# Delta rule: block inverse started from 16-row diagonal blocks, inverted by VectorE and moved by DMA

### What does this kernel compute?

```python
decay = jnp.exp(jnp.where(tril, G[..., :, None] - G[..., None, :], -jnp.inf))
kb = k * beta[..., None]
A = jnp.where(tril_strict, jnp.einsum('bhncd,bhnsd->bhncs', kb, k) * decay, 0.0)
rhs = jnp.concatenate([v * beta[..., None], kb * jnp.exp(G)[..., None]], axis=-1)
sol = lax.linalg.triangular_solve(eye + A, rhs, left_side=True, lower=True, unit_diagonal=True)
u, w = sol[..., :Dv], sol[..., Dv:]
```

### What does the change do?

- Levels 1 to 3, the initial scaling to `XT` and the transposes that gave the first `X` are removed. `X` and `XT` are instead set to zero by GpSimd and their 16-row diagonal blocks are filled in by DMA; levels 4 and 5 stay.
- A block is 16x16. There are 8 diagonal blocks in each of 16 tiles, so 128 blocks. Eight DMAs store them from `AT` to a DRAM buffer (rows of 64 bytes), one DMA loads it back with one block per partition. beta takes a like way: one store of a small table and eight loads of single values.
- VectorE inverts all 128 blocks at once by forward substitution, 15 steps of two dependent operations on at most 64 elements per partition, and writes the inverse and its transpose, scaled by beta.
- Two DMAs store these and sixteen put the blocks (rows of 64 bytes) into `X` and `XT`. All these DMAs are issued by ScalarE.
- On TensorE the second half of the z projection now stands behind the transposes of v, and the small product behind `pair_k` is gone. 29 instead of 23 small products stand ahead of the second block.

```diff
@@ -286,16 +286,25 @@
         dt_row, alog_row = small[:, 144:152], small[:, 152:160]
         g_in, beta, soft_g = small[:, 160:176], small[:, 176:192], small[:, 192:208]
         G_col, G_end, eG, root_k, tail = (small[:, 208 + 16 * i:224 + 16 * i] for i in range(5))
-        square_k, square_q, beta_k, pair_k = (small[:, 304 + 16 * i:320 + 16 * i] for i in range(4))
+        square_k, square_q, beta_k = (small[:, 304 + 16 * i:320 + 16 * i] for i in range(3))
         ea_row = small[:, 288:296]
         qT, kT, vT = cols8(10), cols8(11), cols8(12)
         q_sq, k_sq = cols8(7), cols8(8)
         k_sums, q_sums = unit(9, 0, HALF), unit(9, HALF, 2 * HALF)
         eGB, decay = probs(3), probs(4)
-        diag, pairs = probs(5), probs(8)
-        AT, qkT, N1 = probs(6), probs(7), probs(5)
-        AT_level = [probs(8), probs(9)]
-        XT, X = probs(11), probs(12)
+        B = 16
+        NB = P // B
+        diag_blocks, inverse, inverseT, inner, outer = (unit(15, 256 * i, 256 * i + 256).rearrange("p (r c) -> p r c", c=B) for i in range(5))
+        beta_block, beta_pairs = unit(15, 1280, 1280 + B), small[:, 352:368]
+        beta_dram = nc.dram_tensor("delta_beta", [P, B], F32, kind="Internal").ap()
+        block_dram, inverse_dram, inverseT_dram = (nc.dram_tensor(f"delta_{n}", [P, B * B], F32, kind="Internal").ap()
+                                                   for n in ("blocks", "inverse", "inverse_t"))
+        MOVED = {}
+        for step_name, n in (("beta_out", 1), ("beta_in", NB), ("blocks_out", NB), ("blocks_in", 1), ("inverse_out", 2), ("inverse_in", 2 * NB)):
+            MOVED[step_name] = 16 * n + max(MOVED.values(), default=0)
+        AT, qkT, N1 = probs(6), probs(7), probs(12)
+        AT_level = {4: probs(8), 5: probs(9)}
+        XT, X = probs(11), probs(5)
...
             pe.wait_ge(*after("x2_ready", 2))
-            small_products(23, 0)
+            small_products(29, 0)
             pe.wait_ge(S["conv_ready"], FT)
             pe.wait_ge(S["mod_ready"], 2)
             pe.wait_ge(S["x3_ready"], 2)
...
@@ -902,10 +909,8 @@
             def span(j):
                 return slice(j * P, (j + 1) * P)
 
-            pe.wait_ge(*after("pair_ready", 1))
             for half in range(2):
-                if half == 1:
-                    pe.wait_ge(S["mixed_a_ready"], 2)
+                pe.wait_ge(S["mixed_a_ready"], half + 1)
                 for n in range(8 * half, 8 * half + 8):
                     m = pe.matmul(ps[:, 4 + n // 4, (n % 4) * P:(n % 4 + 1) * P], kT[:, n // 2, span(n % 2)], kT[:, n // 2, span(n % 2)],
                                   start=True, stop=True)
@@ -918,45 +923,40 @@
                     m = pe.transpose(ps[:, 4 + 2 * j + h // 4, (h % 4) * P:(h % 4 + 1) * P], kT[:, h, span(j)], ident)
             m.then_inc(made("k_turned"), 1)
             pe.wait_ge(*after("qkT_ready", 1))
-            for i in range(2):
-                ring_wait(pe, C_Z[i])
-                project_rows(C_Z[i], (2 * i, 2 * i + 1), h1T)
+            ring_wait(pe, C_Z[0])
+            project_rows(C_Z[0], (0, 1), h1T)
             pe.wait_ge(*after("k_rows_ready", 2))
             for j in range(NT):
                 for h in range(NH):
                     m = pe.transpose(ps[:, 4 + 2 * j + h // 4, (h % 4) * P:(h % 4 + 1) * P], vT[:, h, span(j)], ident)
             m.then_inc(made("v_turned"), 1)
-
-            pe.wait_ge(S["XT_ready"], 1)
-            pe.wait_ge(S["z_ready"], 4)
-            each(0, lambda o, h, j, n: pe.transpose(o, XT[:, n, :], ident)).then_inc(made("X_turned"), 1)
-            pe.wait_ge(*after("v_rows_ready", 1))
+            ring_wait(pe, C_Z[1])
+            project_rows(C_Z[1], (2, 3), h1T)
 
             def four(g, out0, f):
                 for n in range(4 * g, 4 * g + 4):
                     m = f(ps[:, out0 + g, (n % 4) * P:(n % 4 + 1) * P], n)
                 return m
 
-            for level in range(1, 6):
-                A_l = AT_level[level % 2]
-                pe.wait_ge(S["level_masked"], level)
-                for g in range(4):
-                    pe.wait_ge(S["X_ready"], 4 * (level - 1) + g + 1)
-                    if level == 2:
-                        pe.wait_ge(S["N1_ready"], g + 1)
-                    four(g, 0, lambda o, n: pe.matmul(o, A_l[:, n, :], X[:, n, :], start=True, stop=True)).then_inc(S["T1_done"], 1)
-                if level > 1:
-                    for g in range(4):
-                        four(g, 4, lambda o, n: pe.transpose(o, X[:, n, :], ident)).then_inc(S["XT_done"], 1)
-                for g in range(4):
-                    pe.wait_ge(S["N1_ready"], 4 * (level - 1) + g + 1)
-                    if level > 1:
-                        pe.wait_ge(S["XT_ready"], 4 * (level - 2) + g + 2)
-                    if level < 5:
-                        four(g, 4, lambda o, n: pe.matmul(o, XT[:, n, :], N1[:, n, :], start=True, stop=True)).then_inc(S["X_done"], 1)
-                    else:
-                        four(g, 0, lambda o, n: pe.matmul(o, N1[:, n, :], XT[:, n, :], start=True, stop=True)).then_inc(S["XT_done"], 1)
-            pe.wait_ge(S["XT_ready"], 1 + 4 * 5)
+            pe.wait_ge(S["blocks_moved"], MOVED["inverse_in"])
+            pe.wait_ge(S["level_masked"], 2)
+            for g in range(4):
+                pe.wait_ge(S["z_ready"], g + 1)
+                four(g, 0, lambda o, n: pe.matmul(o, AT_level[4][:, n, :], X[:, n, :], start=True, stop=True)).then_inc(S["T1_done"], 1)
+            pe.wait_ge(*after("v_rows_ready", 1))
+            for g in range(4):
+                pe.wait_ge(S["N1_ready"], g + 1)
+                four(g, 4, lambda o, n: pe.matmul(o, XT[:, n, :], N1[:, n, :], start=True, stop=True)).then_inc(S["X_done"], 1)
+            for g in range(4):
+                pe.wait_ge(S["X_ready"], g + 1)
+                four(g, 0, lambda o, n: pe.matmul(o, AT_level[5][:, n, :], X[:, n, :], start=True, stop=True)).then_inc(S["T1_done"], 1)
+            for g in range(4):
+                four(g, 4, lambda o, n: pe.transpose(o, X[:, n, :], ident)).then_inc(S["XT_done"], 1)
+            for g in range(4):
+                pe.wait_ge(S["N1_ready"], 4 + g + 1)
+                pe.wait_ge(S["XT_ready"], g + 1)
+                four(g, 0, lambda o, n: pe.matmul(o, N1[:, n, :], XT[:, n, :], start=True, stop=True)).then_inc(S["XT_done"], 1)
+            pe.wait_ge(S["XT_ready"], 8)
             each(4, lambda o, h, j, n: pe.matmul(o, kbG[:, j, h * P:(h + 1) * P], XT[:, n, :], start=True, stop=True)).then_inc(made("w_done"), 1)
 
             def dn_heads(f):
@@ -1357,20 +1357,42 @@
             act.activation(root_k, root_k, ACT.Exp, scale=0.5).then_inc(made("G_exp"), 1)
             act.wait_ge(*after("tail_diff", 1))
             act.activation(tail, tail, ACT.Exp).then_inc(made("G_exp"), 1)
+            act.wait_ge(*after("beta_pairs_ready", 1))
+            act.dma_start(beta_dram, beta_pairs).then_inc(S["blocks_moved"], 16)
             act.wait_ge(*after("dec_ready", 1))
             act.activation(eGB.rearrange("p n c -> p (n c)"), bank(0, 4), ACT.Exp).then_inc(made("eGB_ready"), 1)
             act.activation(decay, decay, ACT.Exp).then_inc(made("dec_exp"), 1)
+            act.wait_ge(S["att_pv"], 4)
+            act.wait_ge(S["blocks_moved"], MOVED["beta_out"])
+            with nc.allow_non_contiguous_dma(reason="single scale factors, one per row of a block"):
+                for b in range(NB):
+                    d = slice(b * B, (b + 1) * B)
+                    act.dma_start(beta_block[d, :], beta_dram[d, :].rearrange("r n -> n r")).then_inc(S["blocks_moved"], 16)
+            act.wait_ge(*after("AT_ready", 1))
+            with nc.allow_non_contiguous_dma(reason="64-byte rows of the diagonal blocks"):
+                for b in range(NB):
+                    d = slice(b * B, (b + 1) * B)
+                    act.dma_start(block_dram[d, :].rearrange("n (r c) -> r n c", c=B), AT[d, :, d]).then_inc(S["blocks_moved"], 16)
+            act.wait_ge(S["blocks_moved"], MOVED["blocks_out"])
+            act.dma_start(diag_blocks.rearrange("p r c -> p (r c)"), block_dram).then_inc(S["blocks_moved"], 16)
             for i in range(2):
+                if i == 1:
+                    act.wait_ge(*after("base_ready", 2))
+                    act.dma_start(inverse_dram, inverse.rearrange("p r c -> p (r c)")).then_inc(S["blocks_moved"], 16)
+                    act.dma_start(inverseT_dram, inverseT.rearrange("p r c -> p (r c)")).then_inc(S["blocks_moved"], 16)
+                    act.wait_ge(S["base_set"], 4)
+                    act.wait_ge(S["blocks_moved"], MOVED["inverse_out"])
+                    with nc.allow_non_contiguous_dma(reason="64-byte rows of the diagonal blocks"):
+                        for b in range(NB):
+                            d = slice(b * B, (b + 1) * B)
```

(81 more changed lines are left out.)

### What does the profiler show before the change?

One profiled execution on the slowest core, in us unless ns is written; L12 is line 12 of the kernel. 1 busy time (PEld: TensorE's weight loads), 2 busy tenths in 40 slices (PEclk: granted clock), 3 DMA queues, 4 the chain that ended last, 5 costly groups with the idle time before them and its releaser, 6 DMA issues.

```text
span 1349.6 us, 21657 instructions
## 1 busy us (share of the span) xinstructions
PE 1174.8 (87%) x8814; PEld 825.5 (61%) x8815; DVE 425.2 (32%) x937; ACT 241.9 (18%) x515; POOL 147.3 (11%) x76
## 2 busy tenths in 40 slices
PE   7999999999999999999999999976857767775764
PEld 5646588887468888889599885643423333443331
DVE  2113133234652624443354212322221212221243
ACT  1302022211021110461021101211111111111112
POOL 0540020001840000002540000000000000000020
PEclk9999999999999999999999999987988888998897
DMA  9339746743446454332210177299999999699993
GB/s 326 126 124 362 263 169 215 271 154 124 169 152 206 140 180 180 125 126 95 92 63 1 54 283 291 95 396 426 429 428 428 427 428 398 261 429 429 429 428 137
DMA packets 72906, 332.69 MB, mean 247 GB/s; under 512 B 9473, under 2 KB 10625, under 8 KB 57618
## 3 DMA queue, kind: packets, MB, share of 16 engines
q1 hardware_dynamic: 72850, 331.88, 62.6%
HBM read 330.82 MB, written 1.05 MB: 246 GB/s over the span
## 4 chain that ended last, share of the span: by engine, by line
PE 70%; DMA 16%; issue 5%; DVE 4%; ACT 2%; PEld 1%; PEldq 1%; SPq 0%; POOL 0%; DVEq 0%; ACTq 0%
PE ps L504 18%; DMA main<-in_w_up 14%; PE ps L677 10%; PE ps L1123 6%; PE ps L701 4%; PE ps L514 4%; PE ps L558 4%; PE ps L1138 2%; PE ps L1028 2%; PE ps L1113 2%; PE ps L947 1%; PE ps L644 1%; DMA main<-in_l_ffn_w_up 1%; PE ps L956 1%; PE ps L892 1%
## 5 line engine op out<-in xcount | busy, mean ns | idle before, releaser
L1123 PE MATMUL ps<-main 128*32 128x256 f32 x2176 | 158.2, 455 | 121.1 <-DMA main<-in_w_up 84.1
L504 PE MATMUL ps<-main 128*128 128x256 f32 x1088 | 238.6, 381 | 0.0
L504 PEld LDWEIGHTS ps<-main 128*128 128x128 f32 x1088 | 207.1, 191 | 31.5 <-issue 3.5
L1123 PEld LDWEIGHTS ps<-main 128*32 128x32 f32 x2176 | 84.1, 130 | 195.1 <-DMA main<-in_w_up 92.7
L677 PE MATMUL ps<-main 128*128 128x256 f32 x704 | 153.2, 380 | 1.4 <-DMA main<-in_l_ffn_w_up 0.8
L677 PEld LDWEIGHTS ps<-main 128*128 128x128 f32 x704 | 133.4, 190 | 20.8 <-issue 2.1
L1972 DVE TENSOR_TENSOR main<-main,ps 64x256 f32<-64x256 f32 x34 | 14.4, 423 | 236.6 <-ACT main L1424 236.6
L1565 DVE SCALAR_TENSOR_TENSOR main<-ps,cols,main 128x255 f32<-128x255 f32 (+1 forms) x88 | 38.4, 477 | 97.2 <-ACT main L1265 94.2
L1138 PE MATMUL ps<-main 128*32 128x256 f32 x1088 | 65.8, 381 | 1.8 <-ACT main L1430 0.9
L701 PE MATMUL ps<-main 128*128 128x512 f32 x154 | 66.5, 593 | 0.8 <-DVE small L1595 0.8
L1424 ACT ACTIVATE main<-ps 64x256 f32<-64x256 f32 x34 | 12.8, 376 | 264.6 <-PE ps L1123 264.6
(11 more groups left out here) (366 smaller groups left out, 1338.9 us busy)
## 6 DMA issues: line engine op xcount, KB each, us to landing
main<-in_w_up SPq DMA_DIRECT2D x32, 2048.0 KB, 29.1
main<-in_w_gate SPq DMA_DIRECT2D x32, 2048.0 KB, 24.6
main<-in_w_down SPq DMA_DIRECT2D x32, 2048.0 KB, 33.5
main<-in_w_in SPq DMA_DIRECT2D x15, 2048.0 KB, 7.8
main<-in_w_ada SPq DMA_DIRECT2D x12, 2048.0 KB, 10.0
main<-in_l_ffn_w_up SPq DMA_DIRECT2D x22, 1024.0 KB, 4.9
main<-in_l_gla_w_in SPq DMA_DIRECT2D x6, 2048.0 KB, 13.3
main<-in_l_ffn_w_down SPq DMA_DIRECT2D x11, 1024.0 KB, 4.9
```

The costliest lines, as they stand in the source:

```text
L504: m = pe.matmul(ps[:, banks[m4 // 2], (m4 % 2) * T:(m4 % 2) * T + T], chunk8(n)[:, k, m4 * P:(m4 + 1) * P], act[:, k, :], start=(k == 0), ...
L1123: m = pe.matmul(ps[q * SLOTS:(q + 1) * SLOTS, 5, 0:T], xsel[s][:, k, :], w, start=(k == 0), stop=(k == KD - 1))
```

### How long did it take before?

| | |
|---|---|
| time, median of 3 runs | 1357.94 us (1351.02 to 1360.71) |
| the profiled execution's own time | 1351.42 us |
| its span | 1349.6 us |
| TensorE matmul (PE) busy | 1174.8 us, 87% |
| VectorE (DVE) busy | 425.2 us, 32% |
| ScalarE (ACT) busy | 241.9 us, 18% |
| GpSimd (POOL) busy | 147.3 us, 11% |
| HBM read | 330.82 MB |
| chain that ended last | PE 70%, DMA 16%, issue 5%, DVE 4% |

### Did it help?

The kernel now needs 1.1% less time.

The changed kernel took 1341.13 us (median of 4 runs, 1338.57 to 1344.36) against 1354.48 us for the kernel before, measured beside it: a ratio of 0.9887, 95% interval 0.9853 to 0.992. It is 15 us faster by the ratio, 13 by the medians. The profiled execution took 1344.36 us, with a span of 1342.6 us, against 1351.42 and 1349.6 us in the profile before; the profile before lies 3 us under the median of its kernel and the profile after 3 us over, so the two spans lie only 7.0 us apart.

A forecast was written before the change was run, and what follows sets the result against it. The prediction took TensorE to bound this stage. From 1357.9 us it subtracted about 29 us of dropped TensorE work and added back 2 us for uncertain DMA times, giving 1331 us, range 1322 to 1350.

The forecast's parts named there:

- 29.3 of 46.2 us: TensorE from end of v transposes (675.6) to finished XT (721.8): 46.2 us, of which 16.9 stay, so about 29 go.
- ready at about 674 us: Last block load into TensorE's input lands about 674 us, before the z projection ends near 675.5.
- subtracted 2 us for doubt: Taken off the 29 us gain, because slack was one or two microseconds on estimated DMA times.
- some 33 small dependent operations of 0.2 to 0.3 us: VectorE's substitution after its four k products, claimed to run from 650.6 to about 659 us.
- the end of GpSimd's masks: GpSimd's masks claimed over at about 657 us, before TensorE's second product needs them.
- The stores of the blocks and the reload: Detour out of AT, ready about 641.4: eight issues of about 0.4 us and landing give 647, reload 650.
- The sixteen loads: ScalarE issues them in 6 us after storing the inverses (about 664); last lands about 674, beside a 2 MB weight load.
- The way to end slower that the prediction named: 32 strided transfers on ScalarE's queue at about 3 us each, serially: start near 735, time near 1390 us; slower, chance 0.07.
- a gain on TensorE here reaches the end: The 29 us reach the end: TensorE's chain runs to the experts' weights, whose loads (788 us) shift with it.

### Why was the prediction right in direction and short on what the detour costs?

**Main cause of the gain.** The kernel became 1.1% faster (1341.1 against 1354.5 us, ratio 0.9887) because TensorE, which bounds the stage, no longer does three levels of the block inverse and the transposes around them: 29.3 of 46.2 us, as the prediction had it, 2.5 of them the transposes for the first X and a wait for VectorE. With GpSimd's four wide products put behind VectorE's substitution, and nothing else changed, the stage from the end of the projections and transposes to the first projection behind the recurrence was 28.5 us shorter than before and the kernel took 1321.3 us, ratio 0.9761. That is the dropped work without the losses.

**Main cause of the shortfall.** The prediction was 1331 us; the measured time was 1341. It took TensorE's input to be ready at about 674 us, in time for the end of the z projection at 675.4, and subtracted 2 us for doubt. The input came at 687.2. The step that failed is the price of the substitution: "some 33 small dependent operations of 0.2 to 0.3 us" from 650.6 to about 659. The operations do cost 0.17 to 0.23 us by themselves, but the first four lasted 1.6, 4.4, 4.4 and 4.4 us and the whole 22.5 us, because GpSimd ran its four wide products of 4.5 us at that time. Each held operation ended within 0.3 us of the end of a GpSimd product. The inverses were ready at 672.9 us, when ScalarE, which was to store them, had been free since 661.1: that is 11.7 of the 13 us, and the loads were 2 us over their price. With the four products behind it, the substitution took 8.6 us and TensorE's wait fell from 11.8 to 0.65 us; with two of the four behind it, two operations were held instead of four, and the kernel took 1338.1 us. The prediction had noted the end of GpSimd's masks, but only asked whether they were ready for TensorE, not what they did to VectorE beside them.

The Trainium skill, SBUF — State Buffer, section "Who interferes with whom", says that a VectorE `tensor_tensor` with both inputs in SBUF contends with GpSimd's reads, and that whoever comes second is blocked until the other instruction ends. The trace agrees: operations on 15 elements lasted 4.4 us, while VectorE's products that read PSUM kept 4.61 us for four beside the same GpSimd instruction.

**The transfers.** Their sum was nearly right. The stores of the blocks and the reload were hidden behind VectorE's k products. The sixteen loads were forecast at 10 us (6 to issue, a landing, and some weight traffic) and took 12.1: an issue costs ScalarE 0.47 us, 7.8 us for all, and with a landing 9.2 us when a 2 MB weight load, which started at the same time, was held back; so 2.8 us of the 12.1 are that load's. The store of an inverse landed after 1.8 us alone and 6.3 us beside such a load. The Trainium skill, DMA: Bandwidth & Descriptors, section "Queues, rings and completion order", has each engine take turns between the queues that it has work for, a packet at a time. No run here shows the turns themselves; 2.0 against 5.1 us at the median is in line with them. The way to end slower that the prediction named, 3 us for each transfer one after the other, didn't come: transfers overlap at 0.5 us apart.

**A term that was missing.** The prediction had no cost for TensorE's idle time beyond the time itself. After 11.8 us of idle the granted clock was 0.68 in the next 7 us (partly 1.2 instead of 2.4 GHz), and 0.53 in a stretch that began 28 us after the idle time ended. That is 5.4 us beside the 11.8: 29.3 - 11.8 - 5.4 = 12.1 us, and 12.0 were measured. It is confirmed by two runs without the wait: from the first product of the two levels that are left to the first projection behind the recurrence the change needed 56.2 us, the kernel with GpSimd's products behind the substitution and the one with the wait filled by 100 small products 50.9 each, with the clock at 1.00 up to 722 us. A third slow stretch came at 848 to 864 us: the clock was 0.57, against 1.00 for the same code before and in these two kernels, and it cost 6.0 us more. With 50 small products in the wait, which left 1.6 us of it, the first stretch was gone but the second and the third stayed, and the kernel took 1348.8 us. So the first slow stretch comes from the idle time. The other two were absent in the three profiles in which TensorE waited less than 1 us for its input here (the kernel before and the two just named) and present in the four in which it waited 1.6 us or more, with one profile for each kernel; what sets them off so much later is not shown.

**The way to the end.** That a gain on TensorE here reaches the end was right: in the profile with the 0.65 us wait the first projection behind the recurrence began 30.4 us earlier than before and the span was 33.7 us shorter. In the change, 12.0 us of gain in the stage were 7.0 at the end, as the third slow stretch took 6.0. The medians differ by 13, because the one profile is of an execution 3 us faster than its kernel's median and the other of one 3 us slower. The code behind the stage, the same in all of them, took 590.3 to 608.1 us in the profiles of the changed kernel and its variants, so a stage is to be read by itself and not from the span.

**How far the number was luck.** Between the two profiles the wait and the slow clock took 11.8 + 5.4 + 6.0 = 23.2 of the 29.3 us (6.1 left, 7.0 measured), where the prediction allowed 2. That 1341 us still lie within its 1322 to 1350 is owed to the width of the range and to the difference between the profiles and the medians; no term of the sum foresaw these losses.

### What carries over to other kernels?

When work moves to VectorE from another engine, look at what GpSimd runs in the same stretch: here each of the first four operations of a chain of tiny operations with two SBUF inputs lasted until a wide GpSimd product ended, and putting the GpSimd work that wasn't urgent behind the chain cost one wait instruction and gained 20 us. Price a detour through DRAM by its issues (0.47 us each here), one landing (2 us), and by which weight load starts in the same window (2.8 us here). A wait on TensorE can cost more than itself: beside 12 us of waiting the change lost 5 us to slower products in the same stage and 6 about 160 us later, and neither loss was there in the kernel with a wait of 0.65 us. So look along the whole clock row.

### What was not expected of the hardware?

- VectorE operations of 15 to 28 elements per partition lasted 4.4 us, about the length of one GpSimd product of 128x2048 elements (4.5 us), and the profile books this as VectorE's busy time, not as waiting. The only sign is a max far above the median in the same line (4435 against 218 ns for L1819).
- Small transfers from ScalarE's queue went from 2.0 to 5.1 us to landing beside a 2 MB load of another queue, and single issues rose from 0.47 to 1.6 us.
- TensorE's clock dropped to about half in a second stretch, 28 us after the idle one (0.53), and in a third, 160 us after it (0.57), with TensorE busy for 25.7 of the 28 us to the second.
